# A hybrid attention trunk on eight cores: x's first load on another queue, constants in two parts, one sum a block for the modulation, and all low halves on VectorE

**Profile.** How to read it: one execution, slowest core, us unless ns; L and a number is a source line. 1 busy time by engine, 2 the same in 40 slices (tenths; PEclk the granted TensorE clock), 3 DMA queues, 4 the chain that set the end, 5 groups by cost and what they waited for, 6 DMA issues and landing times.

```text
span 504.8 us, 5980 instructions; the slowest of 8 cores (497.0 to 504.8 us)
## 1 busy us (share of the span) xinstructions
PE 465.0 (92%) x2252; PEld 314.7 (62%) x2252; DVE 289.8 (57%) x473; ACT 158.4 (31%) x267; POOL 104.1 (21%) x52
## 2 busy tenths in 40 slices
PE   4665999999999899999989999999998999999994
PEld 1554878888887688555567647777644664566531
DVE  4899799996879266224032655765765443443202
ACT  4842425444352611221012222554441212022002
POOL 0054669777575710000000000000000000000000
PEclk9977989888898889998989999998899989999999
DMA  8999999989999948999999999988699999899794
GB/s 231 335 329 341 317 321 301 296 296 299 281 321 320 344 127 228 330 342 322 325 327 318 335 330 331 320 286 261 199 292 349 344 328 332 295 315 336 239 306 140
DMA packets 45879, 151.33 MB, mean 300 GB/s; under 512 B 5349, under 2 KB 6133, under 8 KB 45340
## 3 DMA queue, kind: packets, MB, share of 16 engines
q1 hardware_dynamic: 45628, 150.68, 92.0%
q10 hardware_dynamic: 192, 0.27, 0.2%
q0 software_dynamic: 32, 0.01, 0.0%
HBM read 150.39 MB, written 0.55 MB: 299 GB/s over the span
## 4 chain that ended last, share of the span: by engine, by line
PE 67%; DMA 15%; DVE 10%; issue 4%; ACT 3%; SPq 1%; DVEq 0%; ACTq 0%
DMA w_raw<-stream 13%; PE bank L645 8%; PE bank L782 8%; PE bank L646 8%; PE bank L647 8%; DVE w_raw L1272 6%; PE bank L690 4%; PE bank L693 4%; PE bank L803 4%; PE bank L696 3%; PE bank L751 3%; DMA x_sb<-x 2%; PE bank L864 2%; PE bank L866 2%; PE bank L865 2%
## 5 line engine op out<-in xcount | busy, mean ns | idle before, releaser
L1019 ACT ACTIVATE w_hi<-w_raw 128x512 fp32r<-128x512 f32 (+6 forms) x71 | 58.2, 826 | 119.4 <-DMA w_raw<-stream 93.3
L1546 POOL TENSOR_TENSOR w_lo<-w_raw,w_hi 128x896 fp32r<-128x896 f32 (+5 forms) x31 | 72.8, 2356 | 54.1 <-ACT w_hi L1019 54.0
L782 PE MATMUL bank<-w_raw,xo_mix 128*64 128x512 f32 (+2 forms) x288 | 72.5, 566 | 1.0 <-ACT staged L1139 1.0
L645 PE MATMUL bank<-w_hi,h_hi 128*128 128x512 f32 (+1 forms) x128 | 46.3, 362 | 3.4 <-DVE w_lo L1218 3.4
L690 PE MATMUL bank<-h_hi,w_hi 128*128 128x512 f32 x112 | 34.2, 453 | 12.3 <-ACT h_hi L1072 12.3
L646 PE MATMUL bank<-w_lo,h_hi 128*128 128x512 f32 (+1 forms) x128 | 44.0, 343 | 0.0
L647 PE MATMUL bank<-w_hi,h_lo 128*128 128x512 f32 (+1 forms) x128 | 43.9, 343 | 0.0
L1218 DVE TENSOR_TENSOR w_lo<-w_raw,w_hi 128x512 fp32r<-128x512 f32 (+2 forms) x40 | 35.5, 905 | 13.9 <-ACT w_hi L1019 13.7
L1272 DVE CUSTOM_DVE_ANT_0 w_raw<-w_raw,c_bc,half_g 128x1024 f32<-128x1024 f32 x16 | 21.5, 1342 | 35.6 <-DMA w_raw<-stream 35.3
L782 PEld LDWEIGHTS bank<-w_raw,xo_mix 128*64 128x64 f32 x288 | 22.1, 139 | 29.9 <-issue 26.4
L1272 DVE CUSTOM_DVE_ANT_0 w_raw<-w_raw,c_bc,b 128x1024 f32<-128x1024 f32 x16 | 31.7, 1983 | 11.0 <-DMA w_raw<-stream 11.0
(11 more groups left out here) (215 smaller groups left out, 745.2 us busy)
## 6 DMA issues: line engine op xcount, KB each, us to landing
w_raw<-stream SPq DMA_DIRECT2D x233, 512.0 KB, 9.4
w_raw<-stream SPq DMA_DIRECT2D x18, 448.0 KB, 7.8
w_raw<-stream SPq DMA_DIRECT2D x18, 256.0 KB, 11.3
x_sb<-x SPq DMA_DIRECT2D x4, 1024.0 KB, 11.0
w_raw<-stream SPq DMA_DIRECT2D x7, 320.0 KB, 4.6
w_raw<-stream SPq DMA_DIRECT2D x8, 274.0 KB, 9.7
w_raw<-stream SPq DMA_DIRECT2D x8, 262.0 KB, 8.3
w_raw<-stream SPq DMA_DIRECT2D x2, 384.0 KB, 8.0
```

The costliest lines, as they stand in the source:

```text
L645: pe.matmul(dst, a_hi, b_hi, start=first, stop=False)
L782: mm = pe.matmul(dst[rows, 0:n], xo_mix[:, k, 0:OWN], raw(w)[:, ws], start=k < 2, stop=k >= KT - 2)
L1019: act.activation(split(w)[0], raw(w), ACT.Copy).then_inc(hi_done, 1)
L1546: pool.tensor_tensor(lo, raw(w), hi.bitcast(F32), ALU.subtract).then_inc(pool_lo, 1)
```

**Old kernel.**

- time before, median of 3 runs: 511.65 us (505.42 to 511.94)
- the profiled execution: 507.07 us, span 504.8 us
- PE / DVE / ACT / POOL busy: 92% / 57% / 31% / 21% of the span
- DMA, mean: 300 GB/s, 151.33 MB
- GpSimd low half, 128x896, between 60 and 180 us (14 of them): 2550 ns each
- GpSimd `h_lo`, 128x512 (16 of them): 1955 ns each
- VectorE low half, in later stages (40 of them): 905 ns each
- VectorE sums of 128x1024 for shift and scale, between 60 and 180 us (four groups): 1544, 2060, 2093 and 2129 ns each
- ScalarE waiting for the last sum of a step before `h_hi`: 25.8 us in 12 waits

**Task.**

```python
mod = silu(c) @ w_ada + b_ada                    # c: (1, 2048), w_ada: (2048, 6144)
shift, scale, gate = split(mod, 3)
h = rms_norm(x, pre_norm) * (1 + scale) + shift  # x: (512, 2048)
proj = h @ w_in                                  # keys and values of all tokens, the rest of own tokens
...                                              # short convolution, forgetting attention, sparse attention
y = concat(y_a * silu(z_a), y_f * silu(z_f), y_n * silu(z_n)) @ w_out
out = x + gate * rms_norm(y, post_norm)
```

**Change tried.**

- ScalarE's queue issues the load of x's first block; SyncE issues the other three. Of the constants only the identity is loaded at the start; the matrix of ones is set in place by VectorE, and the rest (about 260 KB) is loaded later in the stream.
- ScalarE squares half of the last block of x, and VectorE squares the other half; the sum of both goes into the root through its bias.
- Shift and scale take one sum for a whole block of w_ada (128x2048 in two slots of the ring) where they took two of 128x1024 each. In a block whose first load falls in the last slot of the ring, the halves are loaded in the other order, so that low and high half lie in rising slots.
- All low halves (31 of weights, 16 of h) that GpSimd made are made by VectorE, in its own order of work behind the sums of the step.

```diff
--- before.py
+++ after.py
@@ -178,7 +176,9 @@
         return [("ada", (2 * KT + t // 2, t % 2), HALF) for t in range(a, b)]
     for k in range(KT):
-        units += [("ada", (n, half), HALF) for half in range(2) for n in (KT + k, k)]
+        for n in (KT + k, k):
+            wraps = len(units) % NRAW == NRAW - 1
+            units += [("ada", (n, half), HALF) for half in ((1, 0) if wraps else (0, 1))]
         units += [("first", (k,), FIRST_W)] + early(k)
     units += weave(gate(0, GATES_TAIL), early(KT), over=[1.3, 1.0])
@@ -474,25 +470,24 @@
...
-        ident, tri, ones, stack = (cst[:, i * P:(i + 1) * P] for i in range(4))
+        ident, ones, tri, stack = (cst[:, i * P:(i + 1) * P] for i in range(4))
...
@@ -584,12 +579,11 @@
             def load_x(s):
                 sp.dma_start(x_sb[:, s, :], x[s * P:(s + 1) * P, :]).then_inc(x_in[s], 16)
-
             sp.dma_start(cols[:, :], columns).then_inc(cols_in, 16)
-            sp.dma_start(cst[:, :], consts).then_inc(const_in, 16)
+            sp.dma_start(ident, consts[:, 0:P]).then_inc(ident_in, 16)
             sp.dma_start(hot[:, :], onehot).then_inc(misc_in, 16)
             sp.dma_start(rel[0:BUCKETS, :], rel_bias).then_inc(misc_in, 16)
-            for s in range(ST):
+            for s in range(1, ST):
                 load_x(s)
             def load(u):
@@ -609,6 +603,7 @@
                     sp.wait_ge(xT_mm, 4 * ST)
                     sp.dma_start(xo_T[:, :, :].rearrange("p k n -> p (k n)"), own_cols).then_inc(x_in[ST], 16)
+                    sp.dma_start(cst[:, 2 * P:], consts[:, P:]).then_inc(shapes_in, 16)
                 if u == LATE_AFTER:
                     sp.dma_start(bf[:, :], b_forget.broadcast_to([P, HF])).then_inc(late_in, 16)
@@ -1024,9 +1020,11 @@
                 if s == ST:
                     act.activation(xo_mix[:, :, :], xo_T[:, :, :], ACT.Square).then_inc(x_sq, 1)
                 else:
-                    act.activation(x_squares[:, s % 3, :], x_sb[:, s, :], ACT.Square,
+                    n = HALF if s == ST - 1 else D
+                    act.activation(x_squares[:, s % 3, 0:n], x_sb[:, s, 0:n], ACT.Square,
                                    accum_out=stat[:, s:s + 1]).then_inc(x_sq, 1)
+            act.dma_start(x_sb[:, 0, :], x[0:P, :]).then_inc(x_in[0], 16)
             act.wait_ge(cols_in, 16)
             act.activation(c_tmp[:, :], cols[:, R_C:R_C + KT], ACT.Exp, scale=-1.0).then_inc(c_exp, 1)
             act.wait_ge(c_exp, 1)
@@ -1035,8 +1033,10 @@
             def std(s):
                 act.wait_ge(x_sq, s + 1)
+                if s == ST - 1:
+                    act.wait_ge(half_squared, 1)
                 act.activation(rstd[:, s:s + 1], stat[:, s:s + 1], ACT.Sqrt, scale=1.0 / D,
-                               bias=eps_c[:, :]).then_inc(x_std, 1)
+                               bias=(half_var if s == ST - 1 else eps_c)[:, :]).then_inc(x_std, 1)
             def turned_x(s):
                 for b in range(4):
@@ -1224,11 +1224,12 @@
             dve.memset(eps_c[:, :], EPS)
             dve.memset(stat[:, :], 1.0)
             dve.memset(one_c[:, :], 1.0)
+            dve.memset(ones, 1.0)
             dve.memset(rel[BUCKETS:BUCKETS + 1, :], NEG).then_inc(consts_set, 1)
             dve.wait_ge(c_exp, 1)
             reciprocal_of_one_plus(c_tmp[:, :])
             fence(dve.tensor_tensor(c_act[:, :], cols[:, R_C:R_C + KT], c_tmp[:, :], ALU.mult))
-            dve.wait_ge(const_in, 16)
+            dve.wait_ge(ident_in, 16)
             dve.tensor_tensor(c_diag[:, :, :], c_act[:, :].rearrange("p (k n) -> p k n", n=1).to_broadcast([P, KT, P]),
                               ident.rearrange("p (k n) -> p k n", k=1).to_broadcast([P, KT, P]),
                               ALU.mult).then_inc(diag_done, 1)
@@ -1251,23 +1252,41 @@
                     for b in range(4):
                         dve.wait_ge(xT_mm, b + 1)
                         dve.tensor_copy(*xT_quarter(0, b)).then_inc(xT_dve, 1)
+                elif s == 2:
+
+                    dve.wait_ge(x_in[ST - 1], 16)
+                    dve.tensor_tensor_reduce(x_squares[:, 0, HALF:], x_sb[:, ST - 1, HALF:], x_sb[:, ST - 1, HALF:],
+                                             1.0 / D, EPS, ALU.mult, ALU.add, half_var[:, :]).then_inc(half_squared, 1)
             dve.wait_ge(biases_done, 1)
             dve.wait_ge(c_spread, 4)
+
+            def ada_pair(a):
+
+                u, v = ADA[a], ADA[a + 1]
+                n = LOADS[u][1][0]
+                i = n % KT
+                assert v == u + 1 and LOADS[v][1][0] == n < 2 * KT
+                if n < KT:
+                    scale, bias, end = 1.0, cols[:, R_ADA + i:R_ADA + i + 1], mod_sh
+                else:
+                    scale, bias, end = cols[:, R_PRE + i:R_PRE + i + 1], b1[:, i:i + 1], mod_sc
+                dve.wait_ge(raw_in[u % NRAW], RAW_AT[u])
+                dve.wait_ge(raw_in[v % NRAW], RAW_AT[v])
+                low, high = sorted((u % NRAW, v % NRAW))
+                assert LOADS[u if u % NRAW == low else v][1][1] == 0
+                src = w_raw[:, low:high + 1:high - low, :]
+                dve.tensor_tensor_reduce(src, src, c_bc[:, :].rearrange("p (a n) -> p a n", a=2), scale, bias,
+                                         ALU.mult, ALU.add, end[:, i:i + 1]).then_inc(ada_used, 2)
             def ada_unit(a):
                 u = ADA[a]
                 n, half = LOADS[u][1]
                 i = n % KT
-                if n < KT:
-                    scale, bias, mid, end = 1.0, cols[:, R_ADA + i:R_ADA + i + 1], half_sh, mod_sh
-                elif n < 2 * KT:
-                    scale, bias, mid, end = cols[:, R_PRE + i:R_PRE + i + 1], b1[:, i:i + 1], half_sc, mod_sc
-                else:
-                    scale, bias, mid, end = cols[:, R_POST + i:R_POST + i + 1], b_gate[:, i:i + 1], half_g, g_cols
+                scale, bias, mid, end = cols[:, R_POST + i:R_POST + i + 1], b_gate[:, i:i + 1], half_g, g_cols
                 dve.wait_ge(raw_in[u % NRAW], RAW_AT[u])
                 if half:
-                    dve.wait_ge(ada_used, a if n >= 2 * KT else a - 1)
+                    dve.wait_ge(ada_used, a)
                 src = w_raw[:, u % NRAW, 0:HALF]
                 dve.tensor_tensor_reduce(src, src, c_bc[:, half * HALF:(half + 1) * HALF], scale,
                                          mid[:, i:i + 1] if half else bias, ALU.mult, ALU.add,
@@ -1303,15 +1322,20 @@
             for k in range(KT):
                 if k == 2:
                     set_positions()
-                for q in range(ADA_PER):
-                    ada_unit(ADA_PER * k + q)
+                for q in range(ADA_PER // 2):
+                    ada_pair(ADA_PER * k + 2 * q)
                     if k == OWN_NORM and q == 0:
                         dve.wait_ge(x_std, ST + 1)
                         fence(dve.reciprocal(own_rstd[:, :, :], own_rstd[:, :, :]))
                         dve.tensor_tensor(xo_T[:, :, :], xo_T[:, :, :], own_rstd[:, :, :].to_broadcast([P, KT, HALO]),
                                           ALU.mult).then_inc(own_normed, 1)
-                    if q == FLUSH_AT and k >= 2:
+                    if q == 0 and k >= 2:
                         early_sums(k - 2)
+                for w in STEP_W[k]:
+                    lo_half(w)
+                dve.wait_ge(h_full, k + 1)
+                dve.tensor_tensor(h_lo[:, k, :], x_mix[:, k % 2, :], h_hi[:, k, :].bitcast(F32),
+                                  ALU.subtract).then_inc(h_ready, 1)
             n_ada = [ADA_PER * KT]
             def ada_before(u):
@@ -1320,17 +1344,23 @@
                     n_ada[0] += 1
             early_sums(KT - 2)
+            for w in TAIL_W[:2]:
+                ada_before(WEIGHTS[w])
+                lo_half(w)
             dve.wait_ge(unit_used, FIRST_AT[-1] + 1)
             dve.tensor_copy(ks[:, 1, :], bank[5][:, :]).then_inc(kv_dve, 1)
             for m in (1, 3):
                 dve.tensor_copy(*by_slot(m)).then_inc(kv_dve, 1)
             early_sums(KT - 1)
+            for w in TAIL_W[2:]:
+                ada_before(WEIGHTS[w])
+                lo_half(w)
             for n, e in enumerate(range(NE - N_TAIL, NE)):
-                ada_before(WEIGHTS[EARLY_AT[e]])
                 early_sum(e)
                 for w in ISSUE[N_FIRST - 1][n:n + 1]:
                     lo_half(w)
             assert len(ISSUE[N_FIRST - 1]) <= N_TAIL
+            dve.wait_ge(shapes_in, 16)
             dve.wait_ge(own_hi, KT)
             dve.tensor_tensor(own3[:, :, :, 1], xo_mix[:, :, :], own3[:, :, :, 0].bitcast(F32),
                               ALU.subtract).then_inc(own_lo, 1)
@@ -1540,21 +1570,6 @@
             pool.wait_ge(vec_done, 1)
             pool.dma_start(t5_dram, vec[:, :]).then_inc(t5_out, 16)
-            def lo_half(w):
-                hi, lo = split(w)
-                pool.wait_ge(hi_done, S_OF[w] + 1)
```

(35 more changed lines are left out.)

**Estimate beforehand.** Bound by TensorE's feeding up to about 60 us, then by TensorE. Gains 2 + 3 + 2 = 7 us, perhaps 1 more from short waits, 1 lost to clock; with before's median atop its runs, 503 us, 496.5 to 510.5.

**Effect.** Change in run time: -1.3%.

| | before | changed |
|---|---|---|
| median of the runs | 511.79 us (4) | 506.23 us (4) |
| ratio | 1 | 0.9869 (0.9833 to 0.9904) |
| profiled execution | 507.07 us, span 504.8 us | 498.91 us, span 497.1 us |

The kernel is 1.3% faster, 6.7 us at 511.79 us. The medians include executions in which one die ran at a lower clock than the other; the ratio leaves them out. It is 499.0 us for the kernel before (132 core spans, 0.2) and 492.5 us for the changed one (60 core spans of two sessions, 0.4): 6.5 us.

What follows compares the result with a forecast made beforehand.

Steps and rivals of the forecast that it cites:

- the 2% to which it gave its largest chance: Outcome for the whole kernel: within 2% of before, chance 0.61; faster by over 2% had 0.32, slower 0.07.
- Everything starts 2 us sooner: At the start: x's first block about 1.5 us earlier and half the last square bring TensorE's first step about 2 us sooner.
- The halved squares: At the start: half of x's last square saves about 0.9 of 1.93 us, most returned as VectorE's own 1.1 us.
- The 257 KB fewer in front: At the start: about 260 KB fewer ahead of x, with its first block on its own queue, estimated 1.5 us earlier.
- The start shifts all that follows: After the start: what the change gives before 60 us then shifts all that follows.
- VectorE's sums come down from up to 3.1 us: Steps 1 and 2: without GpSimd a step's sums take about 5 us where they took 6 to 9.
- 5 us come at steps 1 and 2: Steps 1 and 2: h of step 2 at 42 us instead of 47; 3 us of wait, 1.5 to 2 us of slow clock.
- slow restart: TensorE after its wait at step 2: seven matmuls took 3.36 us against 1.88 us; claimed to go, 1.5 to 2 us.
- What is won must come before 60 us, as TensorE is the limit from there: From 60 us on: TensorE is the limit (19.59 of 20 us busy), the stream has room, so gains must come earlier.
- a lower clock of a fuller TensorE: TensorE, fuller after the change, gets a lower clock: 1 us lost.
- The danger named, one line of work on VectorE: VectorE's single line: a waiting low half delays sums and ring slots; 1 us a step costs 16 us, ending at 521 us.

**Why the prediction was right about the time and wrong about several of its steps.**

The forecast was 503 us from 511.65 us: a gain of 7 us in the sum of its steps, and 1.65 us off because the median of before sat at the top of its runs. Measured were 506.23 us and a ratio of 0.9869, 6.7 us, within the 2% to which it gave its largest chance. The finer measure, the mean span of the cores at a granted clock of at least 0.965, has 499.0 us before and 492.5 us after.

The main cause of the gain is that the 47 low halves no longer run on GpSimd: with them given back to GpSimd alone, the mean core span rose by 4.1 of the 6.5 us that the change is worth. A whole-block sum on VectorE went from 2.35 and 2.41 us to 2.97 and 2.82 us beside them, and a low half of 128x896 from 1.09 us on VectorE to 2.82 us on GpSimd, for which TensorE waited. How much each of these two gives was not told apart. That the first is real was shown by itself: with GpSimd doing the like work for nobody beside the changed kernel, the time rose by about 50 us. The one sum a block is worth 2.6 us: with four sums of half a block a step again, the mean core span went from 492.5 to 495.1 us. The new start is worth nothing that could be measured (0.7 us, with an error of 0.6): the kernel before with the new start alone had a mean core span of 498.3 us.

**"Everything starts 2 us sooner" was wrong.** It was built on x's landing alone: fewer bytes in front, own queue, half a square. x did come sooner: ScalarE began to square the first block 1.5 us earlier (8.5 against 10.0 us, medians of the cores). But the first norm and the turning of x wait in VectorE's and TensorE's order behind the spread of c, and that waits for the 86 KB of columns. With 1 MB of x on ScalarE's queue ScalarE could use these at 6.3 us instead of 3.1 us, and the first product matmul came at 31.65 us instead of 30.1 us (medians of the cores). The step that failed: the forecast took the load that is largest for the load that is waited for. The halved squares also missed: ScalarE's part took 1.08 us, but VectorE came to its own 1.22 us only after the norm before it (22.56 us), and ScalarE waited 1.18 us for it. The 257 KB fewer in front are as forecast; of them 193 KB come later in the stream, and the 64 KB of ones are not loaded at all.

**"The start shifts all that follows" was wrong too.** With x's first block issued behind the small loads the first product matmul was 2.2 us earlier and the mean core span was 492.0 us against 492.5 us. Up to 60 us the stream runs at a DMA share of 1.00 in both, and the kernel that starts earlier waits more for it: ScalarE's high halves 16.8 us against 9.9 us and VectorE's sums 3.5 us against 1.3 us between 24 and 60 us (core 4 of each).

**"VectorE's sums come down from up to 3.1 us" was right.** The sum of half a block took between 1.27 and 3.40 us in the kernel before; that of a whole block takes 2.41 us (for shift 2.35 us) in the changed one every time. VectorE's busy time fell from 289.8 to 283.5 us although it took over 47 more operations. The Trainium skill, GPSIMD Engine Reference, section "Specifications", says that GpSimd shares its SBUF interfaces with VectorE and that the two contend where a VectorE instruction has two SBUF inputs. These sums and low halves have two, and the traces agree: 2.41 to 3.91 us for a sum and 0.69 to 1.78 us for `h_lo` with unread GpSimd work beside them.

**"5 us come at steps 1 and 2" was right in kind and too large.** The forecast had 3 us of wait and 2 us of slow restart. From the first matmul of step 0 to that of step 2 it was 17.5 us before and 14.1 us after (medians of the cores), 3.5 us less, and 17.6 us with the new start alone. The slow restart did not go with the shorter wait: the wait ahead of step 2 fell from 5.11 to 2.18 us, but seven matmuls still took 2.31 and then 2.96 us, against 1.88 us undisturbed.

**"What is won must come before 60 us, as TensorE is the limit from there" was wrong by about half.** It rested on a core whose granted clock was 0.86 at that time, where TensorE was busy for 19.6 of 20 us. A core of the same execution at a granted clock of 1.00 had VectorE busy for 20.00 of 20 us between 140 and 160 us and TensorE for 15.21 us; between 100 and 120 us it was TensorE that was full. So VectorE was the limit in part of the stage, where the ring, the sums and `h_hi` stand in one line. Against the kernel with the new start alone, at like clocks, the changed kernel led by 3.4 us at the first early tile, 3.65 us at the end of the stage and 6.8 us at the last output product (as means 3.4, 4.1 and 5.4 us). What came late is in part the one sum a block: with four sums again the loss was 0.5 us at step 2 and 2.15 us at the end of the stage. That of the low halves was 2.9 us at step 2 already, and 2.0 us at the end of the stage.

**The time came out by luck.** The forecast added 2 us that did not come at the start (the first matmul was 1.5 us later), had 5 us at steps 1 and 2 where 3.5 us came, and left out what came behind 60 us, 2 to 3 us; the errors cancel. It also set 1 us aside for a lower clock of a fuller TensorE, a term that no run shows: the granted clock was 0.980 to 0.983 on every core of the changed kernel's profiled execution, and 0.925 to 0.978 in the one before.

**The danger named, one line of work on VectorE, did not come true.** Without GpSimd beside it VectorE needs 4.75 us of sums, 1.09 us for a low half of 128x896 and 0.69 us for `h_lo` a step, and was busy for 16 to 18 of every 20 us from 80 to 180 us (core 4). TensorE did wait for VectorE's copies of early tiles (2.4 us in one wait on core 4), which takes back some of the gain.

**What stays open.** Between the end of the stage and the last output product the lead over the kernel with the new start alone grows by another 3.15 us (1.3 us as a mean over the cores). The clock does not explain it, as both had granted clocks of 0.975 or more; the stream may, as the changed kernel loaded 307 GB/s between 180 and 230 us where the other loaded 284 GB/s (medians of the cores), but no run changed that alone. Nor was the share of the new order of loads in the 2.6 us of the sums found.

**What to carry to other kernels.**

A helper engine is not free because it is idle: what it does beside another engine is paid by that engine, so compare the sum of both with what the one would need alone (here, for a low half of 128x896, 2.6 to 2.8 us on GpSimd plus slower sums on VectorE, against 1.09 us on VectorE alone). Before a stage is called bound by an engine, read it on a core whose granted clock is near 1.00 as well; a slow clock makes TensorE look like the limit where another engine is. The same holds for times of a stage: 7.1 us between two executions at unlike clocks were 3.65 to 5.3 us at like ones. And at the start, follow the chain back from the first instruction that waits: the small load can be the one that counts, and a large one on a second queue delays it.

**What the runs showed of the hardware that was not expected.**

- Work on GpSimd with two SBUF inputs slowed VectorE's two-input operations by a factor of up to 2.7: `h_lo` 0.69 us alone and 1.78 us on average beside it, a sum of 128x2048 2.41 and 3.91 us on average, one of 128x1024 1.27 and up to 3.40 us. 43 GpSimd operations that nothing reads, in 16 steps, cost the kernel 50 us where VectorE was the engine that had the least to spare.
- A load of 1 MB issued on ScalarE's queue at 0.75 us, when SyncE issued 86 KB, moved the first use of the 86 KB from 2.76 to 6.75 us (medians over the cores: 2.7 and 6.3 us).
- Four small copies of VectorE with one input each (128x32) took 3.49 us together on core 0 of the kernel before, beside GpSimd's work, and 0.43 us in the changed kernel. On core 4 of the same execution none of the four took over 0.17 us, so GpSimd's presence alone does not set it.
